# Second attention's output projection: the sums over the first four heads move between the last eight attention steps

**Profiler page.** One profiled execution on the slowest core, in us unless ns is written; L12 is line 12 of the kernel. 1 busy time (PEld: TensorE's weight loads), 2 busy tenths in 40 slices (PEclk: granted clock), 3 DMA queues, 4 the chain that ended last, 5 costly groups with the idle time before them and its releaser, 6 DMA issues.

```text
span 2067.6 us, 25189 instructions
## 1 busy us (share of the span) xinstructions
PE 1995.2 (96%) x10104; PEld 1273.0 (62%) x10104; DVE 943.1 (46%) x1609; ACT 538.2 (26%) x790; POOL 88.2 (4%) x107
## 2 busy tenths in 40 slices
PE   7989999999999999999999999999999999979998
PEld 5767787443444434443444344886988887868886
DVE  5664566323333233322332233565865545546544
ACT  3444342010110101000110110323334434535432
POOL 1210000000000000000000000011400000000000
PEclk9999998999999999999999999999999999989999
DMA  6432246999999999999999999233116454435551
GB/s 243 151 139 82 93 150 250 381 427 427 428 429 427 428 429 427 428 429 427 428 429 427 428 429 404 82 123 122 43 66 230 151 199 168 163 123 186 180 194 71
DMA packets 106449, 560.18 MB, mean 271 GB/s; under 512 B 5904, under 2 KB 11280, under 8 KB 81808
## 3 DMA queue, kind: packets, MB, share of 16 engines
q1 hardware_dynamic: 102528, 551.61, 66.5%
q10 hardware_dynamic: 3856, 7.67, 1.2%
HBM read 558.21 MB, written 1.05 MB: 270 GB/s over the span
## 4 chain that ended last, share of the span: by engine, by line
PE 64%; DMA 22%; DVE 7%; ACT 3%; issue 3%; POOL 2%; SPq 0%; ACTq 0%; POOLq 0%; DVEq 0%
DMA ring<-in_w_gate_up_dram 21%; PE ps L1031 13%; PE ps L766 9%; PE ps L768 9%; PE ps L767 9%; PE ps L1057 5%; PE ps L1006 3%; PE ps L1122 3%; PE ps L994 2%; DVE split_w L1866 2%; PE ps L1130 1%; PE ps L826 1%; POOL small L714 1%; PE ps L1216 1%; PE ps L1202 1%
## 5 line engine op out<-in xcount | busy, mean ns | idle before, releaser
L1031 PE MATMUL ps<-ring,arena 128*64 128x512 f32 x2048 | 451.2, 596 | 9.4 <-DMA ring<-in_w_gate_up_dram 9.4
L1031 PEld LDWEIGHTS ps<-ring,arena 128*64 128x64 f32 x2048 | 142.7, 137 | 301.7 <-issue 276.2
L2242 DVE TENSOR_SCALAR arena<-ps 128x512 f32<-128x512 f32 x32 | 22.1, 692 | 505.7 <-PE ps L1031 505.7
L1833 DVE TENSOR_TENSOR split_w<-ring,split_w 128x1024 fp32r<-128x1024 f32 (+2 forms) x176 | 209.3, 1236 | 83.9 <-ACT split_w L1641 83.2
L1057 PE MATMUL ps<-ring,arena 128*64 128x512 f32 x1024 | 226.8, 595 | 0.0
L766 PE MATMUL ps<-split_w,act_parts 128*128 128x512 f32 (+1 forms) x544 | 209.8, 386 | 2.1 <-issue 2.0
L768 PE MATMUL ps<-split_w,act_parts 128*128 128x512 f32 (+1 forms) x544 | 206.2, 379 | 0.0
L767 PE MATMUL ps<-split_w,act_parts 128*128 128x512 f32 (+1 forms) x544 | 205.9, 378 | 0.0
L1641 ACT ACTIVATE split_w<-ring 128x1024 fp32r<-128x1024 f32 (+2 forms) x176 | 171.5, 1032 | 113.3 <-PE ps L768 113.3
L1057 PEld LDWEIGHTS ps<-ring,arena 128*64 128x64 f32 x1024 | 70.7, 137 | 133.3 <-issue 133.3
L1006 PEld LDWEIGHTS ps<-arena 128*128 128x128 f32 x1056 | 129.9, 200 | 27.5 <-issue 27.5
(11 more groups left out here) (318 smaller groups left out, 2493.7 us busy)
## 6 DMA issues: line engine op xcount, KB each, us to landing
ring<-in_w_gate_up_dram SPq DMA_DIRECT2D x128, 2048.0 KB, 21.9
ring<-in_w_down_dram SPq DMA_DIRECT2D x64, 2048.0 KB, 19.8
ring<-in_f_w_dram SPq DMA_DIRECT2D x28, 2048.0 KB, 7.9
ring<-in_w_in_dram SPq DMA_DIRECT2D x14, 2048.0 KB, 7.9
ring<-in_a_w_in_dram SPq DMA_DIRECT2D x8, 2048.0 KB, 8.0
ring<-in_b_w_qkv_dram SPq DMA_DIRECT2D x6, 2048.0 KB, 8.0
ring<-in_f_w_dram SPq DMA_DIRECT2D x4, 1536.0 KB, 7.4
ring<-in_w_out_dram SPq DMA_DIRECT2D x2, 2048.0 KB, 10.6
```

Source lines behind the costliest of these rows:

```text
L1031: mm = pe.matmul(ps[half, bank, :], xeT[:, 2 * c + j, :], w[:, j, at:at + 512], start=False, stop=(c == 3 and j == 1), skip_group_check=True)
L1833: dve.tensor_tensor(part_place(load, 1, k, n)[:, s_, :], raw_place(load, k, n)[:, s_, :], part_place(load, 0, k, n)[:, s_, :], ALU.subtract)\
L2242: dve.tensor_scalar(gate_c, ps[:, 1, :], 7.0, None, ALU.min).then_inc(m_gate, 1)
```

**Old kernel.**

| | before |
|---|---|
| median of 3 runs | 2068.89 us (2068.42 to 2072.29) |
| profiled execution, its own time | 2069.41 us |
| its span | 2067.6 us |
| PE busy | 1995.2 us (96%) |
| DVE busy | 943.1 us (46%) |
| ACT busy | 538.2 us (26%) |
| chain that ended last, by engine | PE 64%, DMA 22%, DVE 7%, ACT 3%, issue 3%, POOL 2% |

**Computes.**

```python
def moba_attention(x, w_qkv, w_out):
    ...
    o = lax.map(one_query_block, jnp.arange(seq // qb))
    o = o.transpose(1, 0, 3, 2, 4).reshape(bsz, seq, nh * dh)
    return o.astype(x.dtype) @ w_out
...
        h = layer_norm(DEEPNORM_ALPHA * h + mix, ln1_g[i], ln1_b[i])
        h = layer_norm(DEEPNORM_ALPHA * h + swiglu(h, f_w13[i], f_w2[i]), ln2_g[i], ln2_b[i])
```

**Patch.** In the second attention the outputs of heads 0 to 3 are transposed and split early, for both tiles, into bank 3, beside the last projection (events "early"). The sums (0,0), (1,0) and (0,1) of the output projection then do their first four k in pieces, one behind each of the last eight attention steps: four pieces of two k, then four of one k. The sum (1,1) is left whole. Behind the steps remain the transposes of heads 4 to 7 (two banks, 5 and 7), their split, the last four k of three sums, and the fourth sum. The quarters of the second output weight's split move one step earlier (steps 10 to 13 instead of 11 to 14).

```diff
@@ -312,11 +312,19 @@
                 events.append(("attend", step))
                 step += 1
             events.append(("split", LOAD_MOBA + c + 1, 2 * tile + 1))
-    while step < MOBA_UNITS + 2:
+            if c == 5 and tile:
+                events.append(("early", 1))
+    after_half = events.index(("half", 5, 1, 0)) + 1
+    events.insert(after_half, ("early", 0))
+    pieces = [(0, 0, 0, 2), (0, 0, 2, 4), (1, 0, 0, 2), (1, 0, 2, 4)]
+    pieces += [(0, 1, i, i + 1) for i in range(4)]
+    for piece in pieces:
         events.append(("attend", step))
-        if 11 <= step < 15:
-            events.append(("split", LOAD_MOBA_OUT + 1, step - 11))
+        events.append(("out", *piece))
+        if step < 14:
+            events.append(("split", LOAD_MOBA_OUT + 1, step - 10))
         step += 1
+    assert step == MOBA_UNITS + 2
     return events
 
 
@@ -1073,13 +1081,16 @@
             def turned_wait(first, tile, k):
 
                 if k % 4 == 0:
-                    pe.wait_ge(turn_done, first + 2 * tile + k // 4 + 1)
-
-            def second(g, lhs, load, kn, n, turned_at=None, between=None):
+                    at = tile + 2 * (k // 4) if first == TURN_MOBA_OUT else 2 * tile + k // 4
+                    pe.wait_ge(turn_done, first + at + 1)
+
+            def second(g, lhs, load, kn, n, turned_at=None, between=None, ks=None):
 
                 bank = g % GB
-                pe.wait_ge(gemm_free[bank], g // GB)
-                for k in range(kn):
+                k0, k1 = ks or (0, kn)
+                if k0 == 0:
+                    pe.wait_ge(gemm_free[bank], g // GB)
+                for k in range(k0, k1):
                     if between and k == between[0]:
                         between[1]()
                     if turned_at:
@@ -1088,7 +1099,8 @@
                     mm = exact(ps[:, bank, 0:n], lhs(k),
                                [part_place(load, i, kn, n)[:, k, :] for i in range(2)],
                                start=(k == 0), stop=(k == kn - 1))
-                mm.then_inc(gemm_ready, 1)
+                if k1 == kn:
+                    mm.then_inc(gemm_ready, 1)
 
             def tok(tile):
                 s_ = slice(tile * P, (tile + 1) * P)
@@ -1270,11 +1282,13 @@
                 for tile in range(NT):
                     for n in range(2):
                         at = None
+                        ks = (4, KD) if layer and (tile, n) != (1, 1) else None
                         if (tile, n) == (0, 1) and between:
                             at = (KD // 2, between)
                         if (tile, n) == (1, 1):
                             at = (2, lambda: turn_normed(4 * layer))
-                        second(g + 2 * tile + n, tok(tile), load + n, KD, 512, (first, tile), at)
+                        second(g + 2 * tile + n, tok(tile), load + n, KD, 512, (first, tile), at,
+                               ks)
 
             turn_gated(0)
             mixer_out(G_GDN_OUT, LOAD_GDN_OUT, TURN_GDN, 0, lambda: turn_gated(1))
@@ -1402,9 +1416,21 @@
                             mm = pe.transpose(ps[:, 6, kt * P:(kt + 1) * P],
                                               probs_m[:, u % 2, kt * P:(kt + 1) * P], ident)
                         mm.then_inc(mb_pturned, 1)
+                elif event[0] == "early":
+                    tile = event[1]
+                    pe.wait_ge(mb_o, 8)
+                    pe.wait_ge(mb_evac, 8)
+                    if tile:
+                        pe.wait_ge(turn_done, TURN_MOBA_OUT + 1)
+                    four(3, lambda j: o_m[:, tile, j * P:(j + 1) * P]).then_inc(turned, 1)
+                elif event[0] == "out":
+                    _, tile, n, k0, k1 = event
+                    second(G_MOBA_OUT + 2 * tile + n, tok(tile), LOAD_MOBA_OUT + n, KD, 512,
+                           (TURN_MOBA_OUT, tile), None, (k0, k1))
             pe.wait_ge(mb_o, MOBA_UNITS)
-            turn(7, 0, o_m)
-            turn(7, 1, o_m)
+            for tile in range(NT):
+                four(5 + 2 * tile, lambda j: o_m[:, tile, 512 + j * P:512 + (j + 1) * P])\
+                    .then_inc(turned, 1)
             mixer_out(G_MOBA_OUT, LOAD_MOBA_OUT, TURN_MOBA_OUT, 1, None)
             feed_forward(1)
 
@@ -1713,6 +1739,13 @@
                 hidden_out(layer, 11)
                 for load in range(LOAD_FFN[layer] + 15, LOAD_FFN[layer] + 18):
                     cast_load(load)
+
+            def out_high(tile, b, bank):
+
+                act.wait_ge(turned, TURN_MOBA_OUT + 2 * b + tile + 1)
+                act.activation(act_high[:, 4 * b:4 * b + 4, tile * P:(tile + 1) * P],
+                               ps[:, bank, :].rearrange("p (k n) -> p k n", n=P), ACT.Copy)\
+                    .then_inc(act_high_done, 1)
 
             def mixer_norm(layer):
 
@@ -1778,6 +1811,8 @@
                     e += 1
                 elif event[0] == "split":
                     cast_part(event[1], event[2])
+                elif event[0] == "early":
+                    out_high(event[1], 0, 3)
                 elif event[0] == "attend":
                     i = event[1]
                     if i < MOBA_UNITS:
@@ -1797,7 +1832,7 @@
                             act.wait_ge(mb_pv, u)
                         act.activation(probsT_m[:, 0:n], ps[:, 6, 0:n], ACT.Copy).then_inc(mb_pt, 1)
             for tile in range(NT):
-                turn_high(TURN_MOBA_OUT, tile)
+                out_high(tile, 1, 5 + 2 * tile)
             mixer_norm(1)
             feed_forward(1)
             for i in range(6, 8):
@@ -1834,6 +1869,14 @@
                                   raw_place(load, k, n)[:, s_, :],
                                   part_place(load, 0, k, n)[:, s_, :], ALU.subtract)\
                     .then_inc(split_ready, 1)
+
+            def out_low(tile, b, bank):
+
+                dve.wait_ge(act_high_done,
+                            PRE_HIGHS + TURN_MOBA_OUT - TURN_GDN + 2 * b + tile + 1)
+                s_ = (slice(None), slice(4 * b, 4 * b + 4), slice(tile * P, (tile + 1) * P))
+                dve.tensor_tensor(act_low[s_], ps[:, bank, :].rearrange("p (k n) -> p k n", n=P),
+                                  act_high[s_], ALU.subtract).then_inc(turn_done, 1)
 
             def low_load(load):
 
@@ -2625,6 +2668,8 @@
                     m += 1
                 elif event[0] == "split":
                     low_part(event[1], event[2])
+                elif event[0] == "early":
+                    out_low(event[1], 0, 3)
                 elif event[0] == "attend":
                     i = event[1]
                     if i < MOBA_UNITS:
@@ -2657,7 +2702,7 @@
                         dve.reciprocal(inv_m[:, u % 2:u % 2 + 1], sum_m[:, u % 2:u % 2 + 1])\
                             .then_inc(mb_inverted, 1)
             for tile in range(NT):
-                turn_low(TURN_MOBA_OUT, tile)
+                out_low(tile, 1, 5 + 2 * tile)
             mixer_norm(1, G_MOBA_OUT)
             feed_forward(1, None)
```

**Predicted.** DVE and ACT taking turns bound the last attention steps, TensorE everything behind them. Terms: 8.2 + 0.8 - 0.8 - 0.3 = 7.9 us, taken as 7.4 us; forecast 2061.5 us, between 2059.5 and 2064.5 us.

**Outcome.** The edit hardly moved the run time (-0.46%).

| | before | after |
|---|---|---|
| median of 5 runs | 2068.75 us (2068.42 to 2072.29) | 2060.46 us (2057.88 to 2061.37) |
| ratio, 95% interval | | 0.9954 (0.9939 to 0.9968) |
| profiled execution, its span | 2069.41 us, 2067.6 us | 2060.99 us, 2059.2 us |
| PE busy | 1995.2 us (96%) | 1987.2 us (97%) |
| DVE busy | 943.1 us (46%) | 942.3 us (46%) |

The kernel became faster. By medians it is 8.3 us; the ratio puts it at 9.5 us (0.0046 x 2068.75), with an interval of 6.6 to 12.6 us. The ratio fits the means of the five runs (2069.38 and 2059.79 us), and one run of before, 2072.29 us, weighs in the first of them: without it the means differ by 8.9 us instead of 9.6.

A forecast was written before the change was run, and what follows sets the result against it.

The forecast's parts named there:

- the full 8.2 us: Behind the attention loop: 36 products at 0.227 us each move into the steps' gaps, taking 8.2 us off the path.
- The pieces did fit: In the last attention steps: pieces of 1.4 us or 0.7 us fit, at full clock, beside attention work that itself halves.
- The early copies and subtractions: Before the last eight attention steps: they delay the first by about 1.2 us; 0.3 us is left, already counted.
- The sums were to start 0.8 us earlier: Transposes behind the loop: half leave, the rest takes about 1 us instead of 3.49; 0.8 us gained after waits.
- The wait for the first tile's normalisation: Before that tile's transposes: 1.97 us to spare, the product between shrinks by 2.7 us, so TensorE waits 0.8 us.
- waits inside the loop: In the attention loop: an allowance that lowers the summed gain from 7.9 us to 7.4 us.
- DVE's later order: Around the first tile's normalisation behind the loop: costs perhaps 0.3 us more.
- The strongest way to slower: Clock stays 0.50, pieces delay the next scores, eight steps stretch some 10 us: 2071 us; chance of slower 0.03.
- 1.97 us of spare time: Behind the loop: the first tile's normalisation ends at 1862.10, 1.97 us before its transposes at 1864.07.

**Why the prediction came close, and where it failed.**

**The main cause.** Thirty-six matmuls of the output projection, 0.227 us each, left the stretch behind the attention in which TensorE limits the kernel, for gaps in which it waited for DVE and ACT. With the pieces in place this is worth 6.07 us of the 8.30 us gained: a kernel that ran the same pieces but repeated the sums whole behind the steps needed 59.76 us from a common point ahead of the change (a weight split on DVE) to one behind it (the first gate activation of the feed-forward), the kernel after 53.69 us, the kernel before 61.99 us. It is not the full 8.2 us, because shortened sums wait for the last split and start 1.22 us later than whole ones, and because the first tile's normalisation takes some back. The second cause is TensorE's clock. The granted clock in the last steps was 0.50 before (1.2 GHz) and 1.00 after (2.4 GHz). With the early transposes and the moved weight split but without pieces, the stretch takes 63.01 us, 1.02 us more than before; pieces whose sums are thrown away bring that down by 3.25 us. All three kernels traced with pieces ran these steps at 1.00, all three without at 0.50. The Trainium skill, "TensorE: Matmul & The Clock Gate", section "What's actually happening", puts it thus: "the default state is throttled, and activity releases the throttle." The trace agrees: TensorE was busy 9.00 of 15 us at 0.50 before, and 10.66 of 15 us at 1.00 after.

**What held.** Faster by some 0.4%, through a shorter path behind the attention. The pieces did fit: TensorE still waited 1.09 us for ACT after a piece of six products. The early copies and subtractions were to delay the steps by 1.2 us, of which the faster last steps were to leave 0.3 us; with the pieces left out the last attention output came 1.70 us later than before, with them 0.14 us later (25.81 us after the common point, before 25.67). The sums were to start 0.8 us earlier and started 1.01 us earlier. The way from there to the feed-forward was to shorten by 8.2 - 0.8 - 0.3 = 7.1 us and shortened by 7.29 us. The wait for the first tile's normalisation was put at 0.8 us and measured 0.66 us; with the sum (1,0) done whole again it vanished, and the stretch took only 1.9 us longer for twelve matmuls of 2.7 us.

**The step that failed** is the last one: the terms summed to 7.9 us, and the prediction took 7.4 us, half a microsecond less, "for waits inside the loop", which no row showed. Those waits are not there: the last attention output came 0.14 us later than before, less than the 0.3 us that another term already held. The terms themselves came to 8.30 us instead of 7.9: 8.2 for the matmuls, 1.0 for the earlier start, less 0.7 for the wait and 0.2 for what is left, where the prediction had 0.3 for DVE's later order. The predicted time, 2061.5 us, lies 1.0 us above the median of 2060.46 us, but the ratio over all runs puts the kernel at 2059.2 us (0.9954 x 2068.75), just below the range's end of 2059.5 us. The range had too little room on the fast side: of the 2.1 us between 7.4 and 9.5 us, 0.5 is that deduction, 0.4 the sizes of the terms, and 1.2 was not seen in the changed stretch.

**What the 9.5 us of the ratio hold beyond 8.3 us.** Part may be chance, since the interval reaches down to 6.6 us. Two sources of scatter are in the traces. The six profiled executions reach the common point, ahead of everything changed, between 1814.38 and 1818.32 us. And in the last feed-forward TensorE twice waits about 1 us for DVE: in some executions the clock falls after that, in others it does not, and the rest of the span from the first gate activation is 188.7 us (before, after, and the kernel without pieces that leaves the first four k of three sums out) or 187.1 us (the pieces with all sums repeated, the new order without pieces, and the sum (1,0) repeated). The two fastest runs of after (2057.88 and 2058.23 us) have a granted clock of 0.992 over the whole run, the other three 0.991; that fits a clock that did not fall there, but no trace of these two was taken, so it stays open. It stays open, too, why the whole runs show more gain over before than the changed stretch in each kernel run several times: 9.5 us against 8.3 after, 3.1 against 2.2 with all sums repeated, 6.2 against 4.15 with the four k left out, and 1.7 us gained against 1.0 us lost in the new order without pieces.

**The attribution was off.** The prediction gave the clock a part of one small term, the 0.8 us for the earlier start. Had the 36 matmuls vanished with the gaps left empty, its terms would have given nearly the whole gain; the kernel built that way gained 4.15 us in the stretch instead of 8.30. Half clock cost more at two places. With it the last attention steps and the transposes stay slow, so that the sums started 2.03 us later than after. And half clock does not end with the attention: with eight transposes instead of sixteen ahead of the sums, the first matmuls behind them ran 0.63 us long instead of 0.40 us, and the way behind grew by 2.12 us. The strongest way to slower, half clock in the steps with the pieces standing in front of the scores and 2071 us in the end, did not come: the granted clock was 1.00 from 1815 to 1855 us.

**What to carry to other kernels.**

Work that only needs early inputs is worth moving from a stretch that TensorE bounds into gaps where it waits for other engines; count it at the price of the stretch that it leaves, and check that the engine still waits after the piece. Here the filling brought a second gain, because the granted clock in the gaps had been low: 3.25 to 4.15 us of a stretch of some 60 us, 1 to 2 us of it in the first matmuls behind the gaps and what follows them. Shortening one path moves the limit to the next chain: subtract the slack of that chain (here 1.97 us of spare time against 2.7 us removed), and take off nothing for waits that no row shows.

**What the runs showed of the hardware.**

I had not expected the same stretch of program, unchanged between the kernels, to meet or miss a fall of the clock at one and the same place: of six profiled executions, one of each kernel, three met it and three did not. The windows view around the second half of the last feed-forward, first of the kernel before and then of the kernel that ran the pieces and repeated the sums whole:

```profile
2018.00:2038.00 20.00, 18.52 (x75) 15.03 (x76) 11.49 (x14) 8.07 (x9) 0.00 (x0) 0.91 0.27 89
```

```profile
2018.00:2038.00 20.00, 19.07 (x85) 15.71 (x85) 10.99 (x13) 8.08 (x9) 0.00 (x0) 1.00 0.22 79
```

The timeline of the kernel before at that place:

```profile
2018.55 0.41 PE L1290 MATMUL ps<-base,arena 128*128 128x128 f32 x2 [1.02 <-DVE hid_parts L2540]
2019.89 0.50 PE L766 MATMUL ps<-split_w,hid_parts 128*128 128x512 f32 x1 [0.93 <-DVE hid_parts L2540]
...
2021.04 0.63 PE L766 MATMUL ps<-split_w,hid_parts 128*128 128x512 f32 x1
2021.47 0.63 PE L767 MATMUL ps<-split_w,hid_parts 128*128 128x512 f32 x1
```

The kernel with the sums repeated whole has the same two waits, 1.02 and 0.93 us, and keeps its clock; before, eight or so matmuls behind them start 0.43 us apart instead of 0.23, some 1.6 us. What decides it stays open. A gain of this size in one whole run says little; the interval between two fixed points around the change says more.
